# Where the vector engine's convolution taps stand among its sums in the down pass of a gated ConvFFN

## The chip, the cores and the metric

The kernel runs on one NeuronCore of a Trainium2 chip. The metric is device time in microseconds (us), the median over repeated executions; lower is better. The engines are named as in the profile: PE (TensorE, matmuls), DVE (VectorE), ACT (ScalarE), POOL (GpSimd) and SP, whose queue issues the DMAs. Each engine runs its own list of instructions in the order written, and the lists meet only at semaphores.

## The reference

The reference is a trunk of two layers on a sequence of 1024 tokens of width 1024. Each layer has a token mixer (differential attention in the first, neighbourhood attention in the second) and then the gated ConvFFN that matters here:

```python
def conv_ffn(x, w_in, b_in, conv_w, conv_b, w_out, b_out):
    h = x @ w_in + b_in
    hp = jnp.pad(h, ((0, 0), (1, 1), (0, 0)))
    h = hp[:, :-2] * conv_w[0] + hp[:, 1:-1] * conv_w[1] + hp[:, 2:] * conv_w[2] + conv_b
    u, g = jnp.split(h, 2, axis=-1)
    return (u * jax.nn.gelu(g, approximate=False)) @ w_out + b_out
...
x = layer_norm(alpha * x + ff, ln_g[i, 1], ln_b[i, 1])
```

## The kernel before

The change lies in `ffn_stage`, which runs once in each layer. The 2816 hidden features are cut into 22 tiles of 128, f = 0 to 21. A tile f has two halves that the code calls parity 0 (the u side) and parity 1 (the gate side), each 128 features by 1024 tokens.

**Up projection.** For f from 1 on, PE runs `up_seven(f)` (L1269): seven block products of 12 matmuls each, named M5, M2, M1, M3, M4, M7, M6, a fast matrix product with seven in place of eight. POOL prepares the sums of weight pieces and the low parts of the split weights (`quad_add` L1172, `quad_lower` L1179), ACT rounds the high parts (`quad_copy` L1426), and DVE puts the results together in the buffer `H` (`sum_u`, `cross_take`, `main_prepare`, `main_take` at L1587).

**Convolution and gate.** ACT's `centre_tap(f, parity)` (L1443) writes the middle tap of `H` into `C`. DVE's `left` (L1531) and `right` (L1537) add the two outer taps to `C`. ACT applies the gelu (`gate`, L1392), DVE multiplies (`product`, L1542), ACT rounds the high part (`high`, L1400) and DVE takes the low part (`low`, L1547). On ACT, `centre_tap(f, 0)` stands behind the three weight copies `quad_copy(f + 1, ...)` that feed the next tile's first products.

**Down pass.** After every even f from 2 to 18, PE runs `down(f // 2 - 1)` (L1314): 16 outputs r of 128 tokens by 512 columns, six matmuls each (L1310), from the products of the two tiles f - 2 and f - 1. The outputs go in turn to the four PSUM banks `po[:, r % 4]`. DVE's `add` (L1523) adds each to the residual `X` and frees its bank. The lines that tie them together are these, the first and the last on DVE and the middle one in PE's `down(i)`:

```python
def add(r):
    ...
    dve.wait_ge(down_done, r + 1)
    nc.vector.tensor_tensor(out=at, in0=po[:, r % 4], in1=at, op=ALU.add).then_inc(added, 1)
...
for r in range(OUTS):
    if i or r >= 4:
        pe.wait_ge(added, OUTS * i + r - 3)
...
def left(f, parity):
    ...
    dve.wait_ge(tapped, 2 * (f - PLAIN) + parity + 1)
```

So PE may begin output r = 4 of a pass only when output 0 of the same pass has been added. There are nine such passes in a layer and 18 in the kernel. The taps of tile f are worked in the same stretch, among the adds; their product is first needed in the next down pass. For the odd tiles `centre_tap`, `left` and `right` are worked in the following tile's step. Everything on SP in this stretch (the loads at L1107 and L1125) waits for semaphores of POOL and PE.

Of the kernel before, what the change touches and what calls it, by code (L numbers as in the profile page):

```python
# [976 lines left out]
def ffn_stage(nc, name, w_in_d, b_in, conv_w, conv_b, w_out, b_out, g, b, x_out, X, XTh, XTl, ident, alpha, last_layer,  # L977
# [23 lines left out]
    with ExitStack() as ctx:  # L1001
# [217 lines left out]
        def _(pe):  # L1219
# [84 lines left out]
            def products(out, r, f0, n, first, last_f):  # L1304

                t, half = r // 2, r % 2
                for f in range(f0, f0 + n):
                    (ah, al), (wh, wl, _) = a_slot(f), d_slot(f)
                    for j, (a, w) in enumerate(((ah, wh), (ah, wl), (al, wh))):
                        last = nc.tensor.matmul(out, a[:, t * P:(t + 1) * P], w[:, half * BANK:(half + 1) * BANK],  # L1310
                                                start=(f == first and j == 0), stop=(f == last_f and j == 2))
                return last
# [62 lines left out]
        def _(act):  # L1375
# [32 lines left out]
            def down_copy(f):  # L1408
                act.wait_ge(down_in[f % 2], 16 * (f // 2 + 1))
                high_, _, full = d_slot(f)  # L1410
                if f >= FT - 2:
                    act.wait_ge(made, index(FT - 1, M4) + 1)
                nc.scalar.activation(high_, full, ACT.Copy).then_inc(down_high, 1)
# [96 lines left out]
        def _(dve):  # L1510
            def mix_lower(c):
                for half in range(2):
                    dve.wait_ge(mix_high, 2 * c + half + 1)
                    at = slice(2 * half, 2 * half + 2)
                    high, low = places[c]
                    nc.vector.tensor_tensor(out=low[:, at], in0=po[:, at], in1=high[:, at].bitcast(F32),
                                            op=ALU.subtract).then_inc(mix_low, 1)

            def add(r):
                t, half = r // 2 % TT, r % 2  # L1520
                at = X[:, t, half * BANK:(half + 1) * BANK]
# [4 lines that stand above are left out]
                a, idx = 2 * f + parity, f + parity * FT  # L1526
                if f < PLAIN:
                    dve.wait_ge(up_out, a + 1)
                else:
                    dve.wait_ge(tapped, 2 * (f - PLAIN) + parity + 1)  # L1530
                nc.vector.scalar_tensor_tensor(out=C[:, parity], in0=H[:, parity, 0:S], scalar=par[:, 1, idx:idx + 1],  # L1531
                                               in1=C[:, parity], op0=ALU.mult, op1=ALU.add).then_inc(conv_link, 1)

            def right(f, parity):
                a, idx = 2 * f + parity, f + parity * FT
                dve.wait_ge(conv_link, a + 1)
                nc.vector.scalar_tensor_tensor(out=C[:, parity], in0=H[:, parity, 2:S + 2], scalar=par[:, 3, idx:idx + 1],  # L1537
                                               in1=C[:, parity], op0=ALU.mult, op1=ALU.add).then_inc(conv_done, 1)

            def product(f):  # L1540
                dve.wait_ge(gated, f + 1)
                nc.vector.tensor_tensor(out=C[:, 0], in0=C[:, 0], in1=C[:, 1], op=ALU.mult).then_inc(prod_ready, 1)  # L1542

            def low(f):
                dve.wait_ge(a_high, f + 1)
                high, out = a_slot(f)
                nc.vector.tensor_tensor(out=out, in0=C[:, 0], in1=high.bitcast(F32), op=ALU.subtract).then_inc(a_low, 1)  # L1547

            def sum_u(f):
                n = f - PLAIN  # L1550
                dve.wait_ge(made, index(f, M1) + 1)
                dve.wait_ge(kept, 2 * n + 1)
                if n:
                    dve.wait_ge(main_part, 2 * n)
                else:
                    dve.wait_ge(mix_low, 2 * B6 + 2)
                    dve.wait_ge(centre_step, 4)
                if f >= 3:
                    dve.wait_ge(added, OUTS * min((f - 1) // 2, GROUPS))
                nc.vector.tensor_tensor(out=U, in0=P11, in1=part[:, 0], op=ALU.subtract).then_inc(u_first, 1)  # L1560
                dve.wait_ge(kept, 2 * n + 2)
                dve.wait_ge(u_first, n + 1)
                nc.vector.tensor_tensor(out=U, in0=U, in1=part[:, 1], op=ALU.subtract).then_inc(u_done, 1)
# [4 lines left out]
            def cross_take(f, parity):  # L1568
                idx = f + parity * FT
                dve.wait_ge(made, index(f, M4 if parity else M3) + 1)  # L1570
                dve.wait_ge(conv_done, 2 * f - 1 + parity)
                nc.vector.scalar_tensor_tensor(out=H[:, parity, here(1 - parity)], in0=(P12, P21)[parity],
                                               scalar=par[:, 0, idx:idx + 1], in1=part[:, parity], op0=ALU.add,
                                               op1=ALU.add).then_inc(cross_h, 1)

            def main_prepare(f, parity):
                n = f - PLAIN
                dve.wait_ge(cross_h, 2 * n + 2 - parity)
                dve.wait_ge(u_done, n + 1)
                nc.vector.tensor_tensor(out=H[:, parity, here(parity)], in0=U, in1=H[:, 1 - parity, here(parity)],  # L1580
                                        op=ALU.add).then_inc(main_part, 1)

            def main_take(f, parity):
                n = f - PLAIN
                dve.wait_ge(made, index(f, M6 if parity else M7) + 1)
                dve.wait_ge(main_part, 2 * n + 2 - parity)
                nc.vector.scalar_tensor_tensor(out=H[:, parity, here(parity)], in0=(P11, P22)[parity],  # L1587
                                               scalar=delta[:, parity, f:f + 1], in1=H[:, parity, here(parity)], op0=ALU.add,
                                               op1=ALU.add).then_inc(main_h, 1)
# [22 lines left out]
            for f in range(PLAIN, FT):  # L1612
                n = f - PLAIN
                behind_down = f % 2 == 1 and 3 <= f < FT - 1
                if not behind_down:
                    left(f - 1, 0), right(f - 1, 0)
                if n == 0:
                    mix_lower(B7)
                if not behind_down:
                    left(f - 1, 1)  # L1620
                if n == 0:
                    mix_lower(B6)
                sum_u(f)
                if not behind_down:
                    right(f - 1, 1)
                cross_take(f, 0)
                main_prepare(f, 1)
                if not behind_down:
                    product(f - 1)
                cross_take(f, 1)  # L1630
                main_prepare(f, 0)
                if not behind_down:
                    low(f - 1)
                main_take(f, 0)
                main_take(f, 1)
                if f % 2 == 0 and f < FT - 2:
                    done = OUTS * (f // 2 - 1)
                    if f == 2:
                        dve.wait_ge(biased, TT)
                    for r in range(4):  # L1640
                        add(done + r)
                    left(f, 0), add(done + 4), add(done + 5)
                    right(f, 0), add(done + 6), add(done + 7)
                    left(f, 1), add(done + 8), add(done + 9)
                    right(f, 1), add(done + 10), add(done + 11)
                    product(f)
                    for r in range(12, OUTS):
                        add(done + r)
                    low(f)
            f = FT - 1  # L1650
# [612 lines left out]
```

## Time and profile before

| | before |
|---|---|
| median of 3 runs | 2861.07 us (2860.31 to 2861.23) |
| the profiled execution, whole | 2861.07 us |
| the same, span of its trace | 2859.3 us |
| mean granted clock of PE | 0.969 |
| PE busy | 2674.9 us, 94% of the span |
| DVE busy | 1918.8 us, 67% |
| POOL busy | 1653.7 us, 58% |
| ACT busy | 1188.8 us, 42% |

The busy times are sums over the whole kernel, with its five stages. PE's figure counts overlapping matmuls as one stretch. A granted clock of 1.00 is 2.4 GHz and 0.50 is 1.2 GHz.

### The profile page before, as it was taken

The numbers are of one execution on the slowest core, as the hardware profiler recorded it, in microseconds if no ns is written. First come the engines' busy times: TensorE is split into PE (matmuls) and PEld (weight loads), VectorE is DVE, ScalarE is ACT, GpSimd is POOL, SyncE is SP. The second block draws the span as 40 slices with busy tenths as digits, with TensorE's granted clock in tenths as the row PEclk, the third lists the DMA queues.
The fourth block names the chain that finished last, engine by engine and source line by source line (L and its number), as shares of the span: only waits on it lengthen the run. The fifth ranks groups of instructions, "written<-read, shape, count | busy, mean of one in ns | idle before, by whom it ended". The sixth has DMA issues, their size and how long they took to land. (4 is left out here: it accounts for less than half of the span.)

```text
span 2859.3 us, 35802 instructions
## 1 busy us (share of the span) xinstructions
PE 2674.9 (94%) x13043; PEld 2235.4 (78%) x13043; DVE 1918.8 (67%) x2474; ACT 1188.8 (42%) x1762; POOL 1653.7 (58%) x1182
## 2 busy tenths in 40 slices
PE   7999999976989999999988999998798999999998
PEld 6888888865868888888777888887676888888876
DVE  3666667664566777667683777777566677666767
ACT  3455444543143333333333555555414333333332
POOL 2434444334377775677763566664447776577775
PEclk9999999987999999999998999999899999999999
DMA  3010000223211111212122122121411121121212
GB/s 113 27 30 29 29 28 22 62 63 117 95 54 44 59 45 45 73 45 59 45 94 53 43 66 53 43 51 23 152 70 53 45 60 45 55 63 45 60 45 89
DMA packets 214044, 163.83 MB, mean 57 GB/s; under 512 B 36283, under 2 KB 195595, under 8 KB 213899
## 3 DMA queue, kind: packets, MB, share of 16 engines
q1 hardware_dynamic: 213755, 161.38, 19.2%
q8 instruction: 89, 1.46, 0.2%
q10 hardware_dynamic: 144, 0.52, 0.1%
q14 instruction: 56, 0.46, 0.1%
HBM read 137.24 MB, written 24.64 MB: 57 GB/s over the span
## 5 line engine op out<-in xcount | busy, mean ns | idle before, releaser
L1179 POOL TENSOR_TENSOR ff_Rl<-raw_weights,ff_Rh 128x512 fp32r<-128x512 f32 x84 | 172.0, 2056 | 298.1 <-ACT ff_Rh L1426 298.1
L1172 POOL TENSOR_TENSOR ff_Rlf<-raw_weights 128x512 f32<-128x512 f32 x210 | 311.1, 1494 | 51.0 <-PE ff_ph L1265 35.8
L1426 ACT ACTIVATE ff_Rh<-ff_Rlf 128x512 fp32r<-128x512 f32 x210 | 132.9, 633 | 418.8 <-POOL ff_Rlf L1172 418.8
L1179 POOL TENSOR_TENSOR ff_Rl<-ff_Rlf,ff_Rh 128x512 fp32r<-128x512 f32 x210 | 292.3, 1410 | 0.0
L1265 PE MATMUL ff_ph<-XTh,ff_Rh 128*128 128x512 f32 x672 | 265.2, 395 | 16.6 <-POOL ff_Rl L1179 12.1
L1265 PE MATMUL ff_ph<-XTl,ff_Rh 128*128 128x512 f32 x672 | 264.7, 394 | 0.0
L1265 PE MATMUL ff_ph<-XTh,ff_Rl 128*128 128x512 f32 x672 | 264.4, 393 | 0.0
L1523 DVE TENSOR_TENSOR X<-ff_po,X 128x512 f32<-128x512 f32 x288 | 195.1, 686 | 81.5 <-PE ff_po L1310 79.6
L1310 PE MATMUL ff_po<-ff_WDh,WH 128*128 128x512 f32 x624 | 244.4, 392 | 0.0
L1310 PE MATMUL ff_po<-ff_WDh,WL 128*128 128x512 f32 x624 | 243.0, 389 | 0.0
L1310 PE MATMUL ff_po<-ff_WDl,WH 128*128 128x512 f32 x624 | 242.9, 389 | 0.0
L555 ACT ACTIVATE da_E<-da_S,da_mn 128x1024 f32<-128x1024 f32 x128 | 142.9, 1117 | 227.7 <-DVE da_mn L668 225.0
L1850 POOL TENSOR_SCALAR na_E<-na_E,na_rden 128x512 f32<-128x512 f32 x128 | 104.6, 818 | 194.3 <-DVE na_rden L2193 193.4
L1265 PE MATMUL ff_ph<-WH,ff_Rl 128*128 128x512 f32 x504 | 196.1, 389 | 0.0
L1265 PE MATMUL ff_ph<-WL,ff_Rh 128*128 128x512 f32 x504 | 196.1, 389 | 0.0
L1265 PE MATMUL ff_ph<-WH,ff_Rh 128*128 128x512 f32 x504 | 196.1, 389 | 0.0
L286 POOL TENSOR_SCALAR da_E<-da_E,da_rden,da_neglam 128x1024 f32<-128x1024 f32 x64 | 76.6, 1197 | 202.2 <-DVE da_rden L682 202.2
L1531 DVE SCALAR_TENSOR_TENSOR ff_C<-ff_H,ff_par,ff_C 128x1024 f32<-128x1024 f32 x88 | 156.9, 1783 | 51.4 <-ACT ff_C L1443 50.1
L1265 PEld LDWEIGHTS ff_ph<-XTh,ff_Rh 128*128 128x128 f32 x672 | 128.0, 190 | 46.4 <-issue 13.7
L355 PE MATMUL da_pa<-XTh,da_wh 128*128 128x512 f32 x360 | 152.2, 423 | 10.0 <-POOL da_wl L280 3.8
L668 DVE CUSTOM_DVE_ANT_0 da_S<-da_S,da_strip 128x1024 f32<-128x1024 f32 x128 | 153.8, 1241 | 8.1 <-PE da_S L369 7.9
L1537 DVE SCALAR_TENSOR_TENSOR ff_C<-ff_H,ff_par,ff_C 128x1024 f32<-128x1024 f32 x88 | 158.0, 1796 | 1.0
(277 smaller groups left out, 7459.5 us busy)
## 6 DMA issues: line engine op xcount, KB each, us to landing
raw_weights<-in_ffn_w_in SPq DMA_DIRECT2D x168, 256.0 KB, 3.3
ff_WDlf<-in_ffn_w_out SPq DMA_DIRECT2D x40, 512.0 KB, 3.9
raw_weights<-in_attn_w_qkv SPq DMA_DIRECT2D x24, 512.0 KB, 3.8
raw_weights<-in_na_w_qkv SPq DMA_DIRECT2D x24, 512.0 KB, 4.2
wo_oraw<-heads_t SPq DMA_DIRECT2D x16, 512.0 KB, 4.6
rpb_rows<-da_rows SPq DMA_DIRECT2D x2, 3840.0 KB, 26.5
na_B<-rpb_rows SPq DMA_DIRECT2D x32, 224.0 KB, 4.3
da_E<-in_x SPq DMA_DIRECT2D x8, 512.0 KB, 5.7
```

The costliest lines, as they stand in the source:

```text
L355: last = nc.tensor.matmul(out[:], w[:, j // 2, k], x[:, k, t0:t0 + BANK], start=(i == 0), stop=(i == 3 * KT - 1))
L555: nc.scalar.activation(E[:, t % 2, c], Sc[c][:], ACT.Exp, scale=-1.0, bias=mn[:, t % 2, c:c + 1], accum_out=den[:, t % 2, c:c + 1]).then_i ...
L668: nc.vector.tensor_tensor_reduce(out=Sc[c][:], in0=Sc[c][:], in1=strip[:, (QT - 1 - t) * P:(QT - 1 - t) * P + S], scale=1.0, scalar=3.0e38 ...
L1172: nc.gpsimd.tensor_tensor(out=Rf[:, i % SLOTS], in0=quad(*a), in1=quad(*b), op=op).then_inc(quad_sum, 1)
L1179: nc.gpsimd.tensor_tensor(out=Rl[:, i % SLOTS], in0=src, in1=Rh[:, i % SLOTS].bitcast(F32), op=ALU.subtract).then_inc(quad_low, 1)
L1265: last = nc.tensor.matmul(out, w, x[:, k], start=(k == 0 and n == 0), stop=(k == HK - 1 and n == 2))
L1310: last = nc.tensor.matmul(out, a[:, t * P:(t + 1) * P], w[:, half * BANK:(half + 1) * BANK], start=(f == first and j == 0), stop=(f == las ...
L1426: nc.scalar.activation(Rh[:, i % SLOTS], src, ACT.Copy).then_inc(quad_high, 1)
L1523: nc.vector.tensor_tensor(out=at, in0=po[:, r % 4], in1=at, op=ALU.add).then_inc(added, 1)
L1531: nc.vector.scalar_tensor_tensor(out=C[:, parity], in0=H[:, parity, 0:S], scalar=par[:, 1, idx:idx + 1], in1=C[:, parity], op0=ALU.mult, o ...
L1537: nc.vector.scalar_tensor_tensor(out=C[:, parity], in0=H[:, parity, 2:S + 2], scalar=par[:, 3, idx:idx + 1], in1=C[:, parity], op0=ALU.mul ...
L1850: nc.gpsimd.tensor_scalar(E[:, b], E[:, b], rden[:, b:b + 1], 1.0, ALU.mult, ALU.mult).then_inc(scaled, 1)
```

## The change

In the down pass of each even f the order of DVE's instructions is another. Before, the first four adds come first, and then `left(f, 0)`. After, `left(f, 0)` comes ahead of all adds, the other three tap instructions each come four outputs earlier than they did, and the adds 6 to 11 stand together behind them. `product(f)`, the last four adds and `low(f)` stay where they are. No instruction is added, removed or altered, and nothing changes on the other engines.

```diff
                 main_take(f, 1)
                 if f % 2 == 0 and f < FT - 2:
                     done = OUTS * (f // 2 - 1)
+                    left(f, 0)
                     if f == 2:
                         dve.wait_ge(biased, TT)
-                    for r in range(4):
+                    add(done), add(done + 1)
+                    right(f, 0), add(done + 2), add(done + 3)
+                    left(f, 1), add(done + 4), add(done + 5)
+                    right(f, 1)
+                    for r in range(6, 12):
                         add(done + r)
-                    left(f, 0), add(done + 4), add(done + 5)
-                    right(f, 0), add(done + 6), add(done + 7)
-                    left(f, 1), add(done + 8), add(done + 9)
-                    right(f, 1), add(done + 10), add(done + 11)
                     product(f)
                     for r in range(12, OUTS):
                         add(done + r)
```

## Rows read from the trace of the kernel before

**Rows 1.** the chain of work that ended last, last down pass: start us, us, what.
```profile
2678.31 38.11 PE ff_ph L1265 x168
2716.41 21.90 PE ff_po L1310 x96
```

**Rows 2.** line L1531: duration in ns min/median/max, first and last start.
```profile
L1531 DVE SCALAR_TENSOR_TENSOR ff_C<-ff_H,ff_par,ff_C x88: 1265/1756/2961, 828.4 to 2807.0; 128x1024 f32<-128x1024 f32 x88
```

**Rows 3.** timeline of PE, down pass of f=4: start us, us, instruction.
```profile
940.48 0.47 PE L1310 MATMUL ff_po<-ff_WDh,WH 128*128 128x512 f32 x1
940.79 0.39 PE L1310 MATMUL ff_po<-ff_WDl,WH 128*128 128x512 f32 x1
...
946.00 0.39 PE L1310 MATMUL ff_po<-ff_WDh,WH 128*128 128x512 f32 x1
```

**Rows 4.** timeline of DVE, same down pass; last row: pass of f=18, layer 2.
```profile
940.30 1.40 DVE L1587 SCALAR_TENSOR_TENSOR ff_H<-ff_ph,ff_delta,ff_H 128x512 f32<-128x512 f32 x2
...
942.12 0.69 DVE L1523 TENSOR_TENSOR X<-ff_po,X 128x512 f32<-128x512 f32 x1 [0.42 <-PE ff_po L1310]
...
947.13 1.74 DVE L1531 SCALAR_TENSOR_TENSOR ff_C<-ff_H,ff_par,ff_C 128x1024 f32<-128x1024 f32 x1 [0.23 <-ACT ff_C L1443]
948.80 1.27 DVE L1523 TENSOR_TENSOR X<-ff_po,X 128x512 f32<-128x512 f32 x2
950.00 1.27 DVE L1537 SCALAR_TENSOR_TENSOR ff_C<-ff_H,ff_par,ff_C 128x1024 f32<-128x1024 f32 x1
...
970.68 0.70 DVE L1560 TENSOR_TENSOR ff_po<-ff_ph,ff_part 128x512 f32<-128x512 f32 x1 [5.78 <-PE ff_ph L1265]
...
2722.92 1.76 DVE L1531 SCALAR_TENSOR_TENSOR ff_C<-ff_H,ff_par,ff_C 128x1024 f32<-128x1024 f32 x1 [0.20 <-ACT ff_C L1443]
```

**Rows 5.** timeline of ACT, down pass of f=4.
```profile
945.32 0.63 ACT L1426 ACTIVATE ff_Rh<-ff_Rlf 128x512 fp32r<-128x512 f32 x1 [1.87 <-POOL ff_Rlf L1172]
945.86 1.23 ACT L1443 ACTIVATE ff_C<-ff_H,ff_par 128x1024 f32<-128x1024 f32 x1
...
962.58 1.06 ACT L1400 ACTIVATE WH<-ff_C 128x1024 fp32r<-128x1024 f32 x1 [5.24 <-PE ff_po L1310]
```

**Rows 6.** timeline of POOL, down pass of f=4 and the steps after.
```profile
947.75 2.27 POOL L1179 TENSOR_TENSOR ff_Rl<-raw_weights,ff_Rh 128x512 fp32r<-128x512 f32 x1
966.44 1.28 POOL L1179 TENSOR_TENSOR ff_Rl<-raw_weights,ff_Rh 128x512 fp32r<-128x512 f32 x1 [16.41 <-ACT ff_Rh L1426]
...
970.82 1.29 POOL L1172 TENSOR_TENSOR ff_Rlf<-raw_weights 128x512 f32<-128x512 f32 x1 [1.43 <-PE ff_ph L1265]
```

**Rows 7.** timeline of all engines, down pass of f=2, layer 1.
```profile
885.04 1.23 ACT L1443 ACTIVATE ff_C<-ff_H,ff_par 128x1024 f32<-128x1024 f32 x1
...
886.02 0.39 PE L1310 MATMUL ff_po<-ff_WDh,WH 128*128 128x512 f32 x1
...
886.82 1.28 DVE L1531 SCALAR_TENSOR_TENSOR ff_C<-ff_H,ff_par,ff_C 128x1024 f32<-128x1024 f32 x1
...
886.93 2.32 POOL L1179 TENSOR_TENSOR ff_Rl<-raw_weights,ff_Rh 128x512 fp32r<-128x512 f32 x1
```

**Rows 8.** timeline, two restarts of PE in layer 1, the second behind DVE.
```profile
1424.22 0.77 PE L1265 MATMUL ff_ph<-XTh,ff_Rh 128*128 128x512 f32 x1 [3.50 <-POOL ff_Rl L1179]
...
1455.98 1.23 DVE L1547 TENSOR_TENSOR WL<-ff_C,WH 128x1024 fp32r<-128x1024 f32 x1 [1.12 <-ACT WH L1400]
...
1457.35 0.47 PE L1310 MATMUL ff_po<-WH 128*128 128x512 f32 x1 [1.39 <-DVE WL L1547]
```

**Rows 9.** eight us of L1265 after three gaps of PE (page's column names).
```profile
core 0: us, PE busy (x) PEld busy (x) DVE busy (x) ACT busy (x) POOL busy (x), PEclk, DMA share, GB/s
834.28:842.28 8.00, 8.00 (x35) 6.63 (x36) 3.69 (x3) 3.89 (x6) 8.00 (x4) 1.00 0.00 0
1424.22:1432.22 8.00, 8.00 (x28) 6.46 (x29) 5.04 (x3) 5.14 (x7) 8.00 (x5) 0.80 0.01 2
2779.92:2787.92 8.00, 8.00 (x23) 6.32 (x24) 5.04 (x3) 4.54 (x6) 7.11 (x5) 0.62 0.00 0
```

## The prediction

> **What bounds the kernel now.** I read the chain of waits first. In the feed-forward stages it is PE alone: two steps of `up_seven` take 38.11 us for 168 matmuls, the down pass behind them 21.90 us for 96, and these two alternate through the passes [rows 1]. The first gives PE's full pace, 38.11 / 168 = 0.2268 us from start to start, and there is no room in it for a wait. So a stop of PE in a down pass isn't won back later; it is added to the end. Then I read the timelines of PE, DVE, ACT and POOL over one down pass, that of f = 4. The reader is to see that PE begins it at 940.48, that its first matmul takes 0.31 us instead of 0.23, and that output r = 4 begins at 946.00 without a pause [rows 3]. DVE is free from 940.30 + 1.40 = 941.70, adds output 0 at 942.12, and later stands idle for 0.23 us until ACT's `centre_tap` releases `left(f, 0)`, which starts at 947.13 [rows 4]. That row is what decides: `left` has a wait of its own, and in this pass its time comes 1.13 us after PE already needs the first bank back. The last steady pass, that of f = 18 in layer 2, shows the same wait and the same length (0.20 and 1.76 us) [rows 4]; the sixteen passes of f = 4 to 18 repeat one another.
>
> **The moved `left(f, 0)`.** ACT starts the tap at 945.86, directly behind the copy for the next tile's M1, for which it waited 1.87 us on POOL [rows 5]. The changed order doesn't touch ACT or POOL, so the tap stays there, and `left` still starts 947.13 - 945.86 = 1.27 us after it. But now adds 0 to 3 are queued behind it on DVE, and PE waits for them: output 4 needs add 0. The next add starts 948.80 - 947.13 = 1.67 us after `left` [rows 4]; it takes 0.69 us [rows 4], so it ends at 949.49. From the end of a DVE instruction to PE's restart it took 1457.35 - (1455.98 + 1.23) = 0.14 us [rows 8]. PE restarts at 949.63 in place of 946.00: 3.63 us. Its first matmul behind a pause costs 0.31 - 0.23 = 0.08 us more [rows 3]. One pass loses 3.71 us, and the sixteen lose 59.4 us.
>
> For f = 2 the tap comes earlier, at 885.04, and `left` could run before it does now (886.82) [rows 7]. With the same steps: 885.04 + 1.27 + 1.67 + 0.69 + 0.14 = 888.81, against 886.02 for output 4 [rows 7]; 2.79 + 0.08 = 2.87 us. There are two such passes, one in each layer: 5.7 us. The `biased` wait, moved behind `left`, is for adds of POOL that were over long before; I take it as nothing. Sum of the stops: 65.1 us.
>
> **Bounds of the stop.** The 1.67 us hold because `left` is stretched to 1.74 us beside a POOL instruction (2.27 us) [rows 4, 6]; alone it takes 1.28 [rows 7]. That would be 0.46 us less in each pass, 56.8 us in all. I take the stretched one, since POOL's instruction is still there. The longest of this line is 2.96 us, 1.22 above the stretched one [rows 2], for 22 us more in all, were another instruction in its way; nothing moved is.
>
> **The other moved taps and adds.** From `left` on, the old order and the new one have the same sequence on DVE (left, two adds, right, two adds), so `right(f, 0)` stays at 950.00 [rows 4]. Add 2 behind it ends by 950.00 + 1.27 + 0.69 = 951.96, taking that pair of tap instruction at 1.27 us; with 0.14 it is 952.10. PE begins output 6 at 949.63 + 0.31 + 11 x 0.2268 = 952.43. So there is no second stop, by 0.3 us; if there were one, of up to 0.5 us, 18 of them would cost 9 us. The adds 6 to 11 find DVE with nothing else to do, and cost nothing: PE's 1.36 us for an output cover an add of 0.69.
>
> **What the taps gain by coming earlier.** Nothing. In the pass before the change `product(f)` was done in time for ACT to stand 5.24 us until PE ended the pass, and only then could `high(f)` overwrite the slot [rows 5]; DVE then idled 5.78 us for the next tile's products [rows 4]. Both are held by PE, and both waits only move with it.
>
> **The clock of PE.** A stop can also lower PE's granted clock. Behind the gap of 3.50 us that ended at 1424.22 [rows 8], the next eight us had a granted clock of 0.80 and 28 matmuls, where full pace (2.4 GHz) gives 35 [rows 9]; the rest was at 1.2 GHz. Two shorter gaps, before 859.83 and 2215.67, ended alike, with 28 (three such rows; one stands). After another gap, near 2780 us, it was 23 [rows 9]. After one that ended at 834.28 it was 35, with no fall at all [rows 9]. The mean loss over the five is (0 + 7 + 7 + 7 + 12) / 5 = 6.6 matmuls, 1.50 us. The new stops are as long as these (3.6 and 2.8 us) and stand in an equally dense stream, and what PE does slowly here isn't hidden. So 18 x 1.50 = 26.9 us. Its ends are 0 and 18 x 12 x 0.2268 = 49 us. The Trainium skill (TensorE: Matmul & The Clock Gate, section "What's actually happening") advises that for modelling "the ramp penalty is <1% of a typical kernel span". By that page the clock's part would end at 28.6 us, and this case's rows reach 49; the worked value lies just inside its rule.
>
> **Sum.** 65.1 + 26.9 = 92 us more. The profiled execution took 2861.07 us, which is also the median of the runs: 2953 us.
>
> **The rivals.**
> - *The stops without the clock.* The granted clock stays at 1.00, as behind 834.28 [rows 9]. Against it stand four gaps of five. 2861 + 65 = 2926 us.
> - *Every stop as costly as the worst gap.* 2861 + 65 + 49 = 2975 us. Speaking for it: a stop of 3.6 us is at the longer end of the five. Speaking against it: the other gap as long, of 3.50, lost 7 matmuls and not 12 [rows 8, 9].
> - *The stop cures itself, no change.* The tap waits on ACT behind POOL's sums. If a stopped PE gave POOL a lead in the next steps, the tap would come earlier against PE, and each us of it would take one us off each stop. DVE ended the tile's `H` at 941.70 [rows 4], so a tap at 942.23 (3.63 us earlier) is allowed by the data, and from there on the stop is gone: 2861 us. Against it: after each pass POOL begins again only behind ACT's copy, 16.41 us idle, and then waits 1.43 us for PE itself [rows 6]. Its chain up to the tap starts from PE's time, so it moves with PE.
> - *The earlier taps are worth something, faster.* It would need `product(f)` or `low(f)` of the pass on PE's path. The 5.24 and 5.78 us of waiting behind them speak against any gain.
>
> **How the numbers follow.** The forecast has a chance of 0.62, the stops without the clock 0.13, the costly clock 0.14, the self-cure 0.04, a gain 0.02, and 0.05 is left for a slower case that I don't see. A measurement of this kernel can tell about 0.2% (6 us) from no change. Slower by more than that are all but two: 0.94. The range goes from 2861 + 57 = 2918, the short stop with no clock loss, a little in, to the costly clock with a second stop, 2861 + 65 + 49 + 9 = 2984: 2922 to 2982.
>
> **What would show it.** In the changed profile PE should have a gap before output 4 of each of 18 passes, of about 3.5 us (2.6 for f = 2), ended by DVE's line L1523 adds; the down pass should take about 21.9 + 3.7 us, and more where the clock falls; the steps of `up_seven` should stay at 38.1. DVE should stand idle 5.4 us (941.70 to 947.13) before `left(f, 0)`, released by ACT L1443. The mean granted clock should fall from 0.969 to about 0.96 (6.6 lost matmuls are 3.2 us at 1.2 GHz, 18 times). The prediction is wrong if the tap comes at another distance from the pass's start than 5.4 us, if PE's gap is elsewhere, or if `up_seven` becomes longer.

## The result, and the profile after

The kernel after the change took 2950.02 us (median of 4 runs, 2947.24 to 2951.07) against 2860.69 us before (4 runs): the ratio is 1.0311, with a 95% interval of 1.0293 to 1.0330, so 89 us slower. The profiled execution took 2948.5 us with a span of 2946.7 us and a mean granted clock of 0.962.

The first view is DVE's timeline after the change, in the down pass of f = 4, which answers to [rows 4].

```profile
940.27 1.40 DVE L1587 SCALAR_TENSOR_TENSOR ff_H<-ff_ph,ff_delta,ff_H 128x512 f32<-128x512 f32 x2
947.08 1.72 DVE L1531 SCALAR_TENSOR_TENSOR ff_C<-ff_H,ff_par,ff_C 128x1024 f32<-128x1024 f32 x1 [5.41 <-ACT ff_C L1443]
948.72 1.28 DVE L1523 TENSOR_TENSOR X<-ff_po,X 128x512 f32<-128x512 f32 x2
949.92 1.27 DVE L1537 SCALAR_TENSOR_TENSOR ff_C<-ff_H,ff_par,ff_C 128x1024 f32<-128x1024 f32 x1
951.11 1.28 DVE L1523 TENSOR_TENSOR X<-ff_po,X 128x512 f32<-128x512 f32 x2
...
975.71 0.70 DVE L1560 TENSOR_TENSOR ff_po<-ff_ph,ff_part 128x512 f32<-128x512 f32 x1 [5.78 <-PE ff_ph L1265]
```

The pass begins at 940.45 here, almost where it began before. `left` starts at 947.08, where it also began before, but DVE has done no add by then: it stood idle for 5.41 us, released by ACT's tap. The first add starts at 948.72; before, it started at 942.12. The next view is PE's timeline after the change over the same stretch, which answers to [rows 3].

```profile
945.33 0.39 PE L1310 MATMUL ff_po<-ff_WDh,WH 128*128 128x512 f32 x1
945.56 0.39 PE L1310 MATMUL ff_po<-ff_WDl,WH 128*128 128x512 f32 x1
945.79 0.39 PE L1310 MATMUL ff_po<-ff_WDh,WL 128*128 128x512 f32 x1
949.46 0.80 PE L1310 MATMUL ff_po<-ff_WDh,WH 128*128 128x512 f32 x1 [3.28 <-DVE X L1523]
950.05 0.63 PE L1310 MATMUL ff_po<-ff_WDl,WH 128*128 128x512 f32 x1
```

The last matmul of output 3 starts at 945.79 and the first of output 4 at 949.46, 0.05 us after the end of add 0 (948.72 + 0.69). The matmuls behind the stop take 0.63 us in the records, not 0.39, and start 0.43 us apart from the second on, not 0.23: the granted clock has fallen to 1.2 GHz. The waits of the whole kernel after the change (engine, line, released by: us in total, times, the longest) show that this happens in each of the 18 passes and that the first of these pairs is new:

```profile
PE ff_po L1310 <- DVE X L1523: 57.9, 18, 3.3
DVE ff_C L1531 <- ACT ff_C L1443: 143.1, 41, 5.4
```

Then the windows of three down passes and one stretch of `up_seven` after the change, columns as in [rows 9]. The first is f = 2, the second and third are f = 4 and f = 8, and the last is the stretch between the passes of f = 4 and f = 6.

```profile
877.73:902.31 24.58, 22.07 (x97) 17.94 (x96) 16.64 (x21) 5.75 (x7) 8.59 (x7) 1.00 0.00 1
...
940.45:967.35 26.90, 23.62 (x97) 19.07 (x97) 17.29 (x22) 5.74 (x7) 9.48 (x7) 0.94 0.00 1
...
1070.41:1098.78 28.37, 25.06 (x97) 20.12 (x97) 17.39 (x22) 5.74 (x7) 9.50 (x7) 0.88 0.00 1
...
967.35:1005.49 38.14, 38.14 (x169) 31.39 (x168) 24.16 (x23) 15.62 (x21) 32.21 (x20) 1.00 0.27 84
```

The same windows of the kernel before, for f = 2, for f = 4 and for the stretch behind it:

```profile
880.58:902.34 21.76, 21.76 (x98) 18.02 (x96) 16.57 (x21) 5.76 (x7) 8.67 (x7) 1.00 0.00 1
940.48:962.32 21.84, 21.84 (x97) 18.10 (x97) 17.40 (x22) 5.76 (x7) 9.54 (x7) 1.00 0.00 1
962.32:1000.50 38.18, 38.18 (x170) 31.33 (x168) 24.18 (x23) 15.63 (x21) 32.25 (x20) 1.00 0.28 83
```

After, the two passes of f = 2 take 24.6 us at a clock of 1.00; of the sixteen others, fourteen take 26.8 to 27.1 us at 0.94 and two 28.35 us at 0.88. The sum over all 18 passes is 90.2 us more than before, while the two spans differ by 87.4 us. The stretches of `up_seven` are as they were (38.14 against 38.18 us). The missing 2.8 us lie ahead of the first pass, which begins at 877.73 instead of 880.58. Nothing that ran there was changed, and in the profiles of the experiments below this pass begins anywhere from 876.9 to 882.4, so it is scatter between executions.

Last, ACT after the change, over the same pass, for what the earlier taps might have gained; it answers to [rows 5].

```profile
945.82 1.23 ACT L1443 ACTIVATE ff_C<-ff_H,ff_par 128x1024 f32<-128x1024 f32 x1
...
967.61 1.06 ACT L1400 ACTIVATE WH<-ff_C 128x1024 fp32r<-128x1024 f32 x1 [10.54 <-PE ff_po L1310]
```

The tap hasn't moved (945.82, before 945.86). `high` now waits 10.54 us for PE where it waited 5.24: all that the pass grew, it waits longer.

### The profile page after: what moved, and what is told of

It is laid out like the page before. It is cut to its first block and busy times, and to the rows that moved or that the text cites. A ratio compares the mean times of both kernels' runs of the same rounds, so it can differ in the third digit from the quotient of the medians.

```text
span 2946.7 us, 35802 instructions
## 1 busy us (share of the span) xinstructions
PE 2703.4 (92%) x13043; PEld 2251.2 (76%) x13043; DVE 1919.8 (65%) x2474; ACT 1187.3 (40%) x1762; POOL 1654.8 (56%) x1182
## 3 DMA queue, kind: packets, MB, share of 16 engines
q8 instruction: 89, 1.46, 0.2%
## 5 line engine op out<-in xcount | busy, mean ns | idle before, releaser
L1310 PE MATMUL ff_po<-ff_WDh,WH 128*128 128x512 f32 x624 | 258.3, 414 | 57.9 <-DVE X L1523 57.9
L1265 PE MATMUL ff_ph<-XTh,ff_Rh 128*128 128x512 f32 x672 | 266.0, 396 | 17.4 <-POOL ff_Rl L1179 12.1
L1265 PE MATMUL ff_ph<-XTl,ff_Rh 128*128 128x512 f32 x672 | 264.5, 394 | 0.0
L1265 PE MATMUL ff_ph<-XTh,ff_Rl 128*128 128x512 f32 x672 | 264.0, 393 | 0.0
L1310 PE MATMUL ff_po<-ff_WDl,WH 128*128 128x512 f32 x624 | 253.4, 406 | 0.0
L1310 PE MATMUL ff_po<-ff_WDh,WL 128*128 128x512 f32 x624 | 252.9, 405 | 0.0
L1531 DVE SCALAR_TENSOR_TENSOR ff_C<-ff_H,ff_par,ff_C 128x1024 f32<-128x1024 f32 x88 | 155.9, 1772 | 144.5 <-ACT ff_C L1443 143.1
L1310 PEld LDWEIGHTS ff_po<-ff_WDh,WH 128*128 128x128 f32 x624 | 123.9, 199 | 95.2 <-DVE X L1523 65.5
L1265 PE MATMUL ff_ph<-WH,ff_Rl 128*128 128x512 f32 x504 | 196.1, 389 | 0.0
L1265 PE MATMUL ff_ph<-WL,ff_Rh 128*128 128x512 f32 x504 | 196.1, 389 | 0.0
L1265 PE MATMUL ff_ph<-WH,ff_Rh 128*128 128x512 f32 x504 | 196.1, 389 | 0.0
L1265 PEld LDWEIGHTS ff_ph<-XTh,ff_Rh 128*128 128x128 f32 x672 | 128.0, 190 | 47.2 <-issue 14.2
```

Of the source, the lines that this page charges most:

```text
L1265: last = nc.tensor.matmul(out, w, x[:, k], start=(k == 0 and n == 0), stop=(k == HK - 1 and n == 2))
```

## The experiments

Seven kernels were run, each timed against the kernel before on the same chip. The first four ran on one chip (before: 2863.16 us), the last three on another (2857.73 us).

**Only the first tap ahead (e1).** In the kernel before, the adds 0 to 3 and `left(f, 0)` change places; the rest of the change is left out.

```diff
-                    for r in range(4):
-                        add(done + r)
-                    left(f, 0), add(done + 4), add(done + 5)
+                    left(f, 0)
+                    for r in range(0, 6):
+                        add(done + r)
                     right(f, 0), add(done + 6), add(done + 7)
```

> Only left(f, 0) is moved ahead of the adds; the other taps and adds keep their old places. Theory (the whole cost is that add 0 stands behind left, which waits for ACT's tap): the same stop as with the full change, 3.5 us in the sixteen steady passes and 2.7 for f = 2, restart of PE 9.0 us after the pass begins, and 2950 us within 4. Rival (part of the cost, or a gain, comes from the other three taps and the bunched adds 6 to 11): it differs from 2950 by more than 4 us.

Measured: 2948.8 us, ratio 1.0300 (1.0283 to 1.0317). The wait has the same shape as with the whole change; its row in the waits of this kernel:

```profile
PE ff_po L1310 <- DVE X L1523: 57.7, 18, 3.3
```

Over the 18 passes of the profile this kernel takes 90.5 us more than the kernel before, and the whole change 90.2. So one moved instruction carries the whole cost, and the other three taps and the bunched adds neither cost nor gain anything that can be measured (the two ratios are known to about 0.2% each).

**The tap made early (e2).** DVE's order is that of the change; on ACT, `centre_tap(f, 0)` of the even tiles stands ahead of the three weight copies.

```diff
+                ahead = f % 2 == 0 and f < FT - 2
                 if f + 1 < FT:
+                    if ahead:
+                        centre_tap(f, 0)
                     quad_copy(f + 1, M5)
...
-                centre_tap(f, 0)
+                if not ahead:
+                    centre_tap(f, 0)
```

> The full change, but on ACT centre_tap(f, 0) of the even tiles stands ahead of the three weight copies. Theory: the tap starts about 941.2 on the scale of the pass at 940.48, left starts 1.27 us later at 942.5, add 0 ends at 942.5 + 1.64 + 0.69 = 944.8, before PE needs it at 946.0: no stop, 2861 us within 4, though DVE's order is that of the change. Rival (DVE's order itself costs, by the work ahead of the adds, not by the wait): above 2900. Second rival (the late weight copies, up to 0.8 us, hold POOL and then PE in up_seven): these steps grow beyond 38.1 us.

Measured: 2862.26 us, ratio 1.0001 (0.9991 to 1.0011), the time of the kernel before. In this kernel and the next the lines of DVE stand four further down: L1527 is `add`, L1535 `left`, L1541 `right` and L1591 `main_take`. In the timeline of all engines, pass of f = 4, which begins at 936.75:

```profile
937.42 1.25 ACT L1443 ACTIVATE ff_C<-ff_H,ff_par 128x1024 f32<-128x1024 f32 x1 [3.03 <-DVE ff_H L1591]
...
938.71 1.45 DVE L1535 SCALAR_TENSOR_TENSOR ff_C<-ff_H,ff_par,ff_C 128x1024 f32<-128x1024 f32 x1 [0.74 <-ACT ff_C L1443]
...
940.07 1.27 DVE L1527 TENSOR_TENSOR X<-ff_po,X 128x512 f32<-128x512 f32 x2
```

Add 0 now ends at 940.76, before PE needs its bank at 942.33, and the stop before output 4 is gone. What is left of PE's waits for adds is small, a row of its weight loads (PEld):

```profile
PEld ff_po L1310 <- DVE X L1527: 4.7, 16, 0.3
```

In all sixteen steady passes it stands before output 8, for add 4, which ends late behind a `left(f, 1)` that takes 2.21 us in the pass of f = 4. The late weight copies cost nothing in `up_seven` (windows of this kernel, the pass and the stretch behind it):

```profile
936.75:958.80 22.05, 22.05 (x98) 18.02 (x98) 18.84 (x22) 5.66 (x7) 11.32 (x7) 1.00 0.01 1
958.80:996.96 38.16, 38.16 (x169) 31.35 (x168) 24.18 (x23) 15.62 (x21) 32.24 (x20) 1.00 0.27 83
```

The sixteen steady passes are about 0.2 us longer than before, 3 us in all, which the medians don't resolve. Of the 89 us, the changed order of DVE is thus worth next to nothing in itself; it costs what its first instruction has to wait.

**The tap a little earlier (e3).** As e2, with the tap between the second and the third copy.

```diff
                     quad_copy(f + 1, M5)
                     quad_copy(f + 1, M2)
+                    if ahead:
+                        centre_tap(f, 0)
                     quad_copy(f + 1, M1)
```

> The full change, but on ACT centre_tap(f, 0) of the even tiles stands ahead of the third copy only, in a place where ACT was idle. Theory: tap at 943.4 instead of 945.9, left at 944.6, add 0 ends at 947.0, PE restarts at 947.0 against 946.0: a stop of 1.1 us in sixteen passes and 0.3 in two, 18 us; 2879 us if stops this short leave the clock alone. Rival (each stop costs the clock's 1.6 us whatever its length): 2908. Rival (the wait isn't the cause): 2950.

Measured: 2892.22 us, ratio 1.0103 (1.0086 to 1.0119). That is between the theory's 2879 and the rival's 2908, and right for neither. The timeline of its f = 4 pass, which begins at 938.13, shows a second stop:

```profile
942.91 3.52 POOL L1179 TENSOR_TENSOR ff_Rl<-ff_Rlf,ff_Rh 128x512 fp32r<-128x512 f32 x2
...
943.95 1.27 DVE L1527 TENSOR_TENSOR X<-ff_po,X 128x512 f32<-128x512 f32 x2
...
944.68 0.50 PE L1310 MATMUL ff_po<-ff_WDh,WH 128*128 128x512 f32 x1 [0.83 <-DVE X L1527]
...
945.14 2.36 DVE L1541 SCALAR_TENSOR_TENSOR ff_C<-ff_H,ff_par,ff_C 128x1024 f32<-128x1024 f32 x1
...
947.43 1.27 DVE L1527 TENSOR_TENSOR X<-ff_po,X 128x512 f32<-128x512 f32 x2
...
948.16 0.50 PE L1310 MATMUL ff_po<-ff_WDh,WH 128*128 128x512 f32 x1 [0.42 <-DVE X L1527]
```

The first stop is as worked out. But `right(f, 0)` now starts while a POOL instruction is running and takes 2.36 us instead of 1.27, so add 2 is late too, and PE stops again before output 6. The sixteen passes take 23.8 us, 1.9 more than before, and the two of f = 2 about 1.0 more: 33 us in all, against 29 measured, with a granted clock of 1.00 in each of the 18. The mechanism stands, and the rival that every stop lowers the clock is out for stops this short; my sum for this run had missed the stretched `right`.

**The stop filled (e4).** The whole change, and PE has 12 extra matmuls ahead of its wait for add 0. They go into the bank `P12`, and their result is never read.

```diff
                 for r in range(OUTS):
+                    if r == 4:
+                        pe.wait_ge(cross_h, 2 * (2 * i + 2 - PLAIN) + 1)
+                        products(P12, 3, 2 * i, 2, 2 * i, 2 * i + 1)
+                        products(P12, 3, 2 * i, 2, 2 * i, 2 * i + 1)
                     if i or r >= 4:
```

> The full change, and PE works 12 extra matmuls (2.7 us, into a bank whose contents are no longer needed; their result is never read) between output 3 and the wait for add 0. Theory: they lie wholly inside the stop of 3.5 us, the granted clock stays at 1.00 in the passes, and only the stops themselves are left: 2861 + 16 x 3.6 + 2 x 2.8 = 2924 us. Rival (the time above the stops has another cause than the clock): 2950 as with the change. Rival (the extra matmuls lengthen the pass): above 2950.

Measured: 2923.84 us, ratio 1.0210 (1.0193 to 1.0227): more work, and 25 us less than e1 on the same chip. Its windows of the passes of f = 4 and f = 8:

```profile
945.21:970.71 25.50, 24.91 (x109) 20.27 (x109) 17.13 (x22) 5.76 (x7) 9.51 (x7) 1.00 0.01 2
1072.54:1098.04 25.50, 24.90 (x109) 20.27 (x109) 17.13 (x22) 5.75 (x7) 9.51 (x7) 1.00 0.00 1
```

The restart stays at 9.0 us after the pass begins, the clock stays at 1.00 in all 18 passes, and the sixteen steady ones are of one length, 25.5 us, 3.66 more than before. Some 0.6 us of the stop stay unfilled. This separates the two parts of the cost: 61 us are the stops, and 25 us the clock.

**One add ahead, two adds ahead (e5, e6).** The kernel before, with `left(f, 0)` behind add 0, and behind add 1. The diff is that of e5; e6 has `range(2)` and `range(2, 6)`.

```diff
-                    for r in range(4):
+                    for r in range(1):
                         add(done + r)
-                    left(f, 0), add(done + 4), add(done + 5)
+                    left(f, 0)
+                    for r in range(1, 6):
+                        add(done + r)
                     right(f, 0), add(done + 6), add(done + 7)
```

> Old order, but left(f, 0) stands behind add 0 in place of add 3. Theory: the first add behind left is now add 1, which ends 8.96 us after the pass begins; PE restarts at 9.0 before output 5, due at 6.9: stops of 2.2 us (16 passes) and 1.3 us (2 passes), 38 us, and 2899 us if the clock stays up, as it did behind the stops of up to 2.8 us for f = 2 in the changed kernel. If the clock falls behind each steady stop too: 2925. Rival (the position of left alone costs, whatever waits behind it): 2949 as with left first.

> Old order, but left(f, 0) stands behind add 1 in place of add 3. Theory: PE restarts at 9.0 us before output 6, due at 8.2: 0.85 us in sixteen passes and nothing for f = 2, 14 us, no fall of the clock: 2875 us. Rival (left's position alone costs): 2949. Rival (a short wait hides in PE's queue): 2861.

Measured: 2912.76 us for one add (ratio 1.0190, 1.0173 to 1.0207) and 2877.01 us for two (1.0060, 1.0041 to 1.0079). With two adds ahead the theory's 14 us meet 19, and the sixteen steady passes in the profile are 22.8 us, 0.9 more than before: 15 us. Another 2.3 us of this profile lie in the last down pass of the first layer, which the edit doesn't touch: its own stop, behind `low`, is there followed by a granted clock of 0.95 (31.15 us against 28.88). The interval of the ratio reaches from 12 to 23 us, so 15 is within it. With one add ahead the time lies between the two values that I gave, and the windows of four neighbouring passes in e5 say why:

```profile
941.15:965.32 24.17, 22.17 (x97) 18.02 (x97) 17.27 (x22) 5.74 (x7) 9.54 (x7) 1.00 0.00 1
1003.48:1029.26 25.78, 23.80 (x97) 19.16 (x97) 17.41 (x22) 5.75 (x7) 9.52 (x7) 0.93 0.00 1
1067.41:1091.58 24.17, 22.19 (x97) 18.02 (x97) 17.27 (x22) 5.74 (x7) 9.53 (x7) 1.00 0.00 1
1129.72:1155.51 25.79, 23.80 (x98) 19.17 (x97) 17.41 (x22) 5.75 (x7) 9.53 (x7) 0.93 0.00 1
```

The stop is the same each time, but the clock falls behind every other one: eight of the sixteen passes take 25.8 us, eight 24.2. That is 16 x 2.33 + 2 x 1.46 + 8 x 1.61 = 53 us against 55 measured.

**The same filling without a stop (e7).** The kernel before with the edit of e4.

> The kernel before with the 12 extra matmuls of the filled run in each of the 18 passes, where there is no stop to fill (their result is never read). Theory (PE is the path in every pass and nothing is won back): 18 x 12 x 0.2268 = 49 us more, 2911 us. Rival (some of it is absorbed by waits of PE elsewhere): below 2900.

Measured: 2910.51 us, ratio 1.0188 (1.0171 to 1.0205), 53 us more. The passes of its profile take 24.5 to 24.6 us, 2.72 more than before, 49 us in all, which is the number expected; the other 4 us lie outside the passes, and the interval of the ratio just reaches down to 49. What delays PE in a down pass is paid in full, and nothing behind it wins any back.

## Why the prediction was right

**What bounds the kernel.** Right: e7 paid for every extra matmul, and `up_seven` kept its 38.1 to 38.2 us for two steps through all the kernels.

**Where the stop is and how long.** Right. PE waits before output 4 of every pass, for add 0, which stands behind `left`, which waits for ACT's tap. The place of the tap, 5.4 us after the pass begins, was the same after the change. The terms: `left` 1.26 us after the tap (1.27 forecast), the first add 1.64 us after `left` (1.67), 0.69 us for the add, and 0.05 us to PE's restart where I had taken 0.14. The pass with the clock kept up is 3.66 us longer (e4), where I had 3.71; for f = 2 it is 2.8, where I had 2.87. Sum: 65.1 us forecast; 61 us by the medians of e4, 64 by its passes.

**What stretches `left`.** The size was right, and my reading of the rows behind it was not. I took the 1.28 us of [rows 7] for the tap alone and put the 1.74 us down to the POOL instruction of 2.27 us. But that instruction starts 0.62 us after `left` [rows 4, 6], and in [rows 7] one of 2.32 us starts 0.11 us after `left`, which stays at 1.28. What counts is the POOL instruction that is already running when the tap starts. POOL after the change, pass of f = 4:

```profile
945.20 2.52 POOL L1179 TENSOR_TENSOR ff_Rl<-ff_Rlf,ff_Rh 128x512 fp32r<-128x512 f32 x2
947.67 2.27 POOL L1179 TENSOR_TENSOR ff_Rl<-raw_weights,ff_Rh 128x512 fp32r<-128x512 f32 x1
```

When `left` starts at 947.08, the first row has 945.20 + 2.52 - 947.08 = 0.64 us to go, and `left` takes 1.72, which is 1.08 more. In e3, `right(f, 0)` starts at 945.14 with 942.91 + 3.52 - 945.14 = 1.29 us to go and takes 2.36, which is 1.07 more. In the kernel before, 114 of the 176 instructions `left` and `right` start while a `tensor_tensor` of POOL is running, and each takes the rest of it plus 1.08 to 1.16 us. So the two run one after the other, and a tap's length depends on the moment at which it starts. For f = 2 `left` grew from 1.28 to 1.73 us by being moved; my sum had the longer value there, by treating both kinds of pass alike.

**That the rest of the change is worth nothing.** Right, by e1. The second stop before output 6, which I had ruled out by 0.3 us, didn't come in the changed kernel: `right(f, 0)` starts at 949.92, just as POOL's row above ends (947.67 + 2.27 = 949.94). In e3 the stop did come, with `right` stretched to 2.36 us. So this bound was sound only for the place at which `left` then stood.

**The clock.** The size was right, 26.9 us forecast against 25 (e1 less e4), but not the spread. I had put 1.50 us on each of the 18 stops. Set against the passes of e4, the two of f = 2 lost none, where I had 3.0 us; of the sixteen others fourteen lost 1.3 to 1.6 us and two about 2.9, 1.65 on average: 26 us by the passes. The two misses cancel, and that the sum came so close is in part luck, since the average was taken over five gaps that had lost between 0 and 12 matmuls each. It was a guide to the sum and none to a single pass. The Trainium skill (TensorE: Matmul & The Clock Gate, section "What's actually happening") puts the ramp below 1% of a typical kernel span, in a passage on the warm-up at a kernel's start. I had laid that on eighteen stops in the middle. The bound happened to hold, with 25 us of 2950, or 0.8%, but the loss goes with the number of stops, so this is no test of it. The upper end of 49 us that I kept from the rows didn't come.

**The rivals.** The stops without the clock (2926 us) is what e4 shows, 2924 us, when PE is kept at work; the changed kernel itself isn't that case. The costly clock (2975 us) is out too: two stops of 18 cost as much as the worst gap. The self-cure is ruled out: with PE's later restart the tap kept its distance from the pass's start, and in e1 to e7 it moved only where ACT's order was changed. A gain is ruled out by e1 and by e2, where the taps are done early and without a stop, and the time is that of before.

What stays open is which stop lowers the clock. Its length alone doesn't decide it: in e5 the same stop did so in every other pass, and in the kernel before a gap of 2.54 us, before 859.83, was followed by a fall, while one of 2.62 us, before 834.28, was not. I have no measurement of what does.

## What to carry to other kernels

Before an instruction is moved ahead on an engine that works in order, compare two times in the trace: when the thing it waits for is ready, and when the work that it is moved past is next needed. Here they lay 1.1 us apart the wrong way, and adding the instruction's own time and that of the add gave the stop. The instruction's own time is to be read at the place to which it moves, by what POOL is doing there. Where the engine that stops is PE, add the clock's share: it was 40% on top of the stops here. And a tap ready late is mended on the engine that makes it, not on the one that waits (e2); that only undoes the loss, though, when the path is elsewhere.

## What the runs showed of the hardware

- The same stop of PE, about 2.0 us without a matmul running, lowered the granted clock in eight of sixteen passes and left it at 1.00 in the other eight (e5). Stops of 0.4 to 0.9 us left it at 1.00 in every pass (e3), and the two of 2.5 us for f = 2 after the change did so as well, while those of 3.3 us lowered it in all sixteen passes. One such fall cost 1.3 to 1.6 us here, twice 2.9.
- Matmuls whose result nobody reads can save time where they fill a stop: 12 of them in each stop took 25 us off the kernel (e4 against e1). Where there was no stop, the same 12 cost 49 us in the passes (e7).
- A `scalar_tensor_tensor` of DVE over 128x1024 took 1.27 us alone. Where a `tensor_tensor` of POOL was running at its start, it took the rest of that instruction plus 1.08 us: 1.72 us after the change, and 2.36 us in e3, where this alone made a second stop.
